# Gate weights loaded later, up weights of two expert pairs in halves, last pair reordered, final multiplications on VectorE

### What is the reference?

```python
# mixer: gate weights wx, wa are 8 blocks of 64 x 64
gate_x = sigmoid(einsum('blnc,ncd->blnd', xb, wx) + bx)
gate_a = sigmoid(einsum('blnc,ncd->blnd', xb, wa) + ba)
...
# experts: 32 of width 256, two used by each token
h = silu(einsum('td,edf->tef', xt, w1)) * einsum('td,edf->tef', xt, w3)
h = h * gates[:, :, None]
y = einsum('tef,efd->td', h, w2)
x = x + y
...
return x * rsqrt(mean(x * x, axis=-1) + EPS) * final_g
```

### Which lines change?

Four edits. (1) GpSimd issues the four loads of the gate weights after the last transposed input tile is written, rather than at the start. (2) The up weights of pair 3 and of pair 15 come in halves along the contracted dimension, each half with a semaphore of its own; pair 3's first half is asked for once the first half of pair 0's up product is done. (3) For the last pair, the down product of pair 14 is made ahead of the up product of pair 15 on TensorE, with VectorE and ScalarE in the same order, and pair 14's down weights are loaded ahead of pair 15's up weights. (4) VectorE does the last multiplication, fused with the scaling, for all five tiles.

```diff
--- before.py
+++ after.py
@@ -40,9 +40,9 @@
 CAP = 64
 NPAIR = NE // 2
 MAX_ROUNDS = -(-TOK // CAP)
-POOL_TILES = (0, 1, 2)
 NSLOT = 6
 NPM = 4
+IN_HALVES = (NSLOT // 2, NPAIR - 1)
 NR = 3
 BIG = 4096
 EPS = 1e-6
@@ -335,9 +335,11 @@
         s_xg = [sem(f"rows_gathered{i}") for i in range(2)]
         s_ys = sem("rows_scattered")
         s_w13 = [sem(f"w13_in{i}") for i in range(NSLOT)]
+        s_w13h = [sem(f"w13_half_{ab}_in") for ab in "ab"]
         s_w2 = [sem(f"w2_in{i}") for i in range(NSLOT)]
         s_tw = sem("xg_transposed")
         s_xgt = sem("xgt_ready")
+        s_ha = sem("h_half_summed")
         s_hw = sem("h_written")
         s_silu = sem("silu_done")
         s_hg = sem("h_gated")
@@ -353,7 +355,6 @@
         s_fr = sem("final_squares_summed")
         s_froot = sem("final_root_ready")
         s_frstd = sem("final_rstd_ready")
-        s_fscaled = sem("final_rows_scaled")
         s_fin = [sem(f"final_ready{i}") for i in range(NT)]
         s_out = sem("y_out")
 
@@ -397,6 +398,11 @@
 
             slot = n % NSLOT
             return r * (NE // NSLOT + (slot < NE % NSLOT)) + n // NSLOT + 1
+
+        def arrived_whole(n, r):
+
+            on_slot = [x for x in range(n % NSLOT, NE, NSLOT) if x // 2 not in IN_HALVES]
+            return r * len(on_slot) + on_slot.index(n) + 1
 
         block = ctx.enter_context(nc.Block())
 
@@ -438,6 +444,14 @@
                 for half, w in enumerate((exp_w1, exp_w3)):
                     sp.dma_start(W13[slot][:, half, :, :], w[0, e].rearrange("(p k) f -> p k f", k=KD)).then_inc(s_w13[slot], 16)
 
+            def load_w13_half(q, part):
+
+                ks = slice(KD // 2 * part, KD // 2 * (part + 1))
+                for n in (2 * q, 2 * q + 1):
+                    for two, w in enumerate((exp_w1, exp_w3)):
+                        sp.dma_start(W13[n % NSLOT][:, two, ks, :], w[0, expert(n)].rearrange("(p k) f -> p k f", k=KD)[:, ks, :]
+                                     ).then_inc(s_w13h[part], 16)
+
             def load_w2(n):
                 slot, e = n % NSLOT, expert(n)
                 sp.dma_start(W2[slot], exp_w2[0, e].rearrange("(p j) d -> p j d", j=2)).then_inc(s_w2[slot], 16)
@@ -462,16 +476,29 @@
                     for n in range(NSLOT):
                         load_w13(n)
                         load_w2(n)
-                for q in range(NPAIR - NSLOT // 2):
+
+                ahead = NSLOT // 2
+                sp.wait_ge(s_ha, r * NE + 2)
+                load_w13_half(ahead, 0)
+                sp.wait_ge(s_hw, r * NE + 2)
+                load_w13_half(ahead, 1)
+                for q in range(1, NPAIR - ahead - 1):
 
                     sp.wait_ge(s_hw, r * NE + 2 * q + 2)
                     for two in range(2):
-                        load_w13(2 * q + two + NSLOT)
-                    if q > 0:
-                        sp.wait_ge(s_yw, r * NE + 2 * q)
-                        for two in range(2):
-                            load_w2(2 * q - 2 + two + NSLOT)
-                sp.wait_ge(s_yw, r * NE + 2 * (NPAIR - NSLOT // 2))
+                        load_w13(2 * (q + ahead) + two)
+                    sp.wait_ge(s_yw, r * NE + 2 * q)
+                    for two in range(2):
+                        load_w2(2 * (q + ahead - 1) + two)
+                q = NPAIR - ahead - 1
+
+                sp.wait_ge(s_yw, r * NE + 2 * q)
+                for two in range(2):
+                    load_w2(2 * (q + ahead - 1) + two)
+                sp.wait_ge(s_hw, r * NE + 2 * q + 2)
+                load_w13_half(NPAIR - 1, 0)
+                load_w13_half(NPAIR - 1, 1)
+                sp.wait_ge(s_yw, r * NE + 2 * q + 2)
                 for n in range(NE - 2, NE):
                     load_w2(n)
 
@@ -502,11 +529,6 @@
                                pattern=[[-1, P]], channel_multiplier=1).then_inc(s_const, 1)
             chain(pool.memset(BDX[:], 0.0))
             chain(pool.memset(BDA[:], 0.0))
-            for bd, w in ((BDX, lru_wx), (BDA, lru_wa)):
-                wv = w[0].rearrange("(m two) c d -> two c m d", two=2)
-                for two in range(2):
-                    pool.dma_start(bd[64 * two:64 * two + 64, :, 64 * two:64 * two + 64], wv[two]).then_inc(s_bd, 16)
-
             st_v = state_hgrn[0].rearrange("b h d e -> b d h e")
             so_v = hgrn_s[0].rearrange("b h d e -> b d h e")
 
@@ -534,6 +556,10 @@
             pool.iota(IOI[:, 2 * NE + CAP:], [[2 * P, NT], [1, 2]], base=-BIG, channel_multiplier=2).then_inc(s_const, 1)
 
             await_ps(pool, ("xt", NT - 1, 1))
+            for bd, w in ((BDX, lru_wx), (BDA, lru_wa)):
+                wv = w[0].rearrange("(m two) c d -> two c m d", two=2)
+                for two in range(2):
+                    pool.dma_start(bd[64 * two:64 * two + 64, :, 64 * two:64 * two + 64], wv[two]).then_inc(s_bd, 16)
             load_state(0)
             load_state(1)
 
@@ -608,10 +634,6 @@
                 pool.wait_ge(s_ys, 16 * base + 16 * NPAIR)
                 pool.sem_inc(s_rdone, 1)
 
-            pool.wait_ge(s_fg, 16)
-            for n, c in enumerate(POOL_TILES):
-                pool.wait_ge(s_fscaled, n + 1)
-                pool.tensor_tensor(OUT[c], OUT[c], FGB, ALU.mult).then_inc(s_fin[c], 1)
             pool.wait_ge(s_small_out, 16 * 5)
             pool.wait_ge(s_sout[0], 16 * 4)
             pool.wait_ge(s_sout[1], 16 * 4)
@@ -797,11 +819,15 @@
             act.sem_inc(s_ya, 1)
             with act.Fori(0, rounds) as r:
                 base = r * NPAIR
-                for q in range(NPAIR):
+                for q in range(NPAIR - 1):
                     silu(q, base)
                     if q > 0:
                         y_copy(q - 1, base, r)
                     ht_copy(q, base)
+
+                y_copy(NPAIR - 2, base, r)
+                silu(NPAIR - 1, base)
+                ht_copy(NPAIR - 1, base)
                 y_copy(NPAIR - 1, base, r)
 
 
@@ -813,9 +839,6 @@
                 act.activation(OUT[c][0:n], X[0:n, c, :], ACT.Square, accum_out=SSQ[0:n, c:c + 1]).then_inc(s_fr, 1)
                 act.wait_ge(s_fr, c + 1)
                 act.activation(RSTD[0:n, c:c + 1], SSQ[0:n, c:c + 1], ACT.Sqrt, scale=1.0 / D, bias=EPSC[0:n, :]).then_inc(s_froot, 1)
-                if c in POOL_TILES:
-                    act.wait_ge(s_frstd, c + 1)
-                    act.activation(OUT[c][0:n], X[0:n, c, :], ACT.Copy, scale=RSTD[0:n, c:c + 1]).then_inc(s_fscaled, 1)
 
 
         @block.vector
@@ -1291,11 +1314,13 @@
                 xgt(0, base)
                 xgt(1, base)
                 gated(0, base)
-                for q in range(1, NPAIR):
-                    if q + 1 < NPAIR:
-                        xgt(q + 1, base)
+                for q in range(1, NPAIR - 1):
+                    xgt(q + 1, base)
                     gated(q, base)
                     y_copy(q - 1, base, r)
+
+                y_copy(NPAIR - 2, base, r)
+                gated(NPAIR - 1, base)
                 y_copy(NPAIR - 1, base, r)
 
 
@@ -1322,8 +1347,6 @@
                     n = ROWS[c - 1]
                     dve.wait_ge(s_froot, c)
                     dve.reciprocal(RSTD[0:n, c - 1:c], RSTD[0:n, c - 1:c]).then_inc(s_frstd, 1)
-                    if c - 1 in POOL_TILES:
-                        continue
                     dve.wait_ge(s_frstd, c)
                     dve.scalar_tensor_tensor(out=OUT[c - 1][0:n], in0=X[0:n, c - 1, :], scalar=RSTD[0:n, c - 1:c],
                                              in1=FGB[0:n], op0=ALU.mult, op1=ALU.mult).then_inc(s_fin[c - 1], 1)
@@ -1602,14 +1625,19 @@
             def up(q, base, r):
 
                 pe.wait_ge(s_xgt, 2 * base + 2 * q + 3)
-                for n in (2 * q, 2 * q + 1):
-                    pe.wait_ge(s_w13[n % NSLOT], 32 * arrived(n, r))
+                if q not in IN_HALVES:
+                    for n in (2 * q, 2 * q + 1):
+                        pe.wait_ge(s_w13[n % NSLOT], 32 * arrived_whole(n, r))
                 for k in range(KD):
+                    if q in IN_HALVES and k % (KD // 2) == 0:
+                        pe.wait_ge(s_w13h[k // (KD // 2)], 64 * (2 * r + IN_HALVES.index(q) + 1))
                     for two in range(2):
                         at = two * CAP
                         ins = pe.matmul(PS[2 + q % 2][at:at + CAP, :], XGT[q % 2][:, k, at:at + CAP],
                                         W13[(2 * q + two) % NSLOT][:, :, k, :], start=(k == 0), stop=(k == KD - 1),
                                         tile_position=(0, at), skip_group_check=True)
+                        if k == KD // 2 - 1:
+                            ins.then_inc(s_ha, 1)
                         if k == KD - 1:
                             ins.then_inc(s_hw, 1)
 
@@ -1661,12 +1689,15 @@
                 turn(1, base, half)
                 up(0, base, r)
                 turn_h(0, base)
-                for q in range(1, NPAIR):
-                    if q + 1 < NPAIR:
```

(7 more changed lines are left out.)

### What did one profiled run look like?

One profiled execution on the slowest core, in us unless ns is written; L12 is line 12 of the kernel. 1 busy time (PEld: TensorE's weight loads), 2 busy tenths in 40 slices (PEclk: granted clock), 3 DMA queues, 4 the chain that ended last, 5 costly groups with the idle time before them and its releaser, 6 DMA issues.

```text
span 605.0 us, 6202 instructions
## 1 busy us (share of the span) xinstructions
PE 503.8 (83%) x2320; PEld 297.0 (49%) x2320; DVE 234.5 (39%) x524; ACT 137.4 (23%) x262; POOL 71.4 (12%) x95
## 2 busy tenths in 40 slices
PE   2999999999999999999943899999688877777600
PEld 2888888646888884454542333334333333333200
DVE  3267112287598777623283211122111111110168
ACT  2311123650425718121120000110000000000233
POOL 5010000010031131000001111112110111100114
PEclk9899999999999999999975899999998888889955
DMA  8514030313034334794083399999999999998273
GB/s 288 165 36 140 0 140 0 135 43 126 15 110 161 87 109 179 304 424 179 35 347 139 99 385 423 420 420 420 419 420 419 421 420 418 421 421 365 92 283 141
DMA packets 33158, 144.72 MB, mean 239 GB/s; under 512 B 6489, under 2 KB 6661, under 8 KB 20320
## 3 DMA queue, kind: packets, MB, share of 16 engines
q1 hardware_dynamic: 25560, 126.75, 52.4%
q0 software_dynamic: 6976, 15.44, 7.8%
q10 hardware_dynamic: 592, 2.13, 0.9%
HBM read 137.49 MB, written 15.10 MB: 252 GB/s over the span
## 4 chain that ended last, share of the span: by engine, by line
PE 22%; SPq 19%; DMA 9%; DVE 6%; issue 2%; ACT 1%; DVEq 0%; POOL 0%; POOLq 0%; ACTq 0%
SPq L439 13%; PE ps L1533 9%; PE ps L1610 7%; SPq L443 6%; DMA SLOT<-in_exp_w 5%; PE ps L1634 3%; DVE X L1318 3%; DMA XS<-xn_rows,SRCI 2%; PE ps L1599 1%; DMA SLOT<-expert_rows 1%; PE ps L1572 1%; DMA expert_rows<-VR,DSTI 1%; PE ps L1343 1%; PE ps L1652 0%; DVE SLOT L1328 0%
## 5 line engine op out<-in xcount | busy, mean ns | idle before, releaser
L1351 PE MATMUL ps<-XNT,WC 128*128 128x264 f32 (+1 forms) x640 | 146.3, 388 | 5.6 <-DMA WC<-in_w_in 4.9
L1351 PEld LDWEIGHTS ps<-XNT,WC 128*128 128x128 f32 x640 | 122.4, 193 | 28.3 <-DMA WC<-in_w_in 5.3
L1266 DVE TENSOR_TENSOR BDX<-ps,BDX 128x256 f32<-128x256 f32 x16 | 6.8, 425 | 140.5 <-ACT BDX L780 140.5
L1533 PE MATMUL ps<-WC,GY 128*128 128x512 f32 x128 | 57.0, 597 | 0.4
L1610 PE MATMUL ps<-SLOT,XNT 128*64 128x512 f32 x192 | 47.3, 649 | 10.2 <-DMA SLOT<-in_exp_w 10.2
L1610 PE MATMUL ps<-WC,XNT 128*64 128x512 f32 x80 | 40.1, 660 | 10.3 <-DMA GY<-in_exp_w 10.3
L780 ACT ACTIVATE BDX<-ps 128x256 f32<-128x256 f32 x16 | 6.1, 384 | 176.4 <-PE ps L1610 176.4
L1610 PE MATMUL ps<-T,XNT 128*64 128x512 f32 x80 | 38.7, 641 | 6.8 <-DMA XRC<-in_exp_w 6.7
L1610 PE MATMUL ps<-GY,XNT 128*64 128x512 f32 x80 | 40.2, 661 | 0.0
L593 POOL DMA_INDIRECT expert_rows<-VR,DSTI x16 | 16.1, 1004 | 204.2 <-PE ps L1599 116.3
L1610 PE MATMUL ps<-XRC,XNT 128*64 128x512 f32 x80 | 38.8, 642 | 0.0
(11 more groups left out here) (271 smaller groups left out, 648.3 us busy)
## 6 DMA issues: line engine op xcount, KB each, us to landing
SLOT<-in_exp_w SPq DMA_DIRECT2D x36, 1024.0 KB, 26.2
WC<-in_exp_w SPq DMA_DIRECT2D x20, 1024.0 KB, 27.0
T<-in_exp_w SPq DMA_DIRECT2D x15, 1024.0 KB, 23.3
WC<-in_w_in SPq DMA_DIRECT2D x6, 2048.0 KB, 8.8
XRC<-in_exp_w SPq DMA_DIRECT2D x10, 1024.0 KB, 25.8
GY<-in_exp_w SPq DMA_DIRECT2D x10, 1024.0 KB, 26.1
XNT<-in_exp_w SPq DMA_DIRECT2D x5, 1024.0 KB, 30.0
WC<-in_w_out SPq DMA_DIRECT2D x2, 2048.0 KB, 7.7
```

Source lines behind the costliest of these rows:

```text
L1351: ins = pe.matmul(ps[:, 0:hi - lo], WC[:, j % 2, k, m * P:(m + 1) * P], XNT[:, k, lo:hi], start=(k == 0), stop=(k == KD - 1))
L1533: ins = pe.matmul(ps[:, :], rows, weights, start=(j == 0), stop=(j == 2 * NH - 1), skip_group_check=True)
```

### What were the times without the change?

| | before |
|---|---|
| median of 3 runs | 607.38 us |
| time of the profiled execution | 606.86 us |
| its span in the profile | 605.0 us |
| TensorE busy | 503.8 us (83%) |
| VectorE busy | 234.5 us (39%) |
| ScalarE busy | 137.4 us (23%) |
| GpSimd busy | 71.4 us (12%) |
| bytes moved by DMA | 144.72 MB, mean 239 GB/s |
| mean granted TensorE clock | 0.926 of full speed |

### Did it help?

New time over old: 0.992, so faster.

The changed kernel takes 601.57 us (median of 6 runs, 599.43 to 603.22), the kernel before 607.02 us (median of 6, 604.44 to 608.99): ratio 0.992, interval 0.9898 to 0.9942. That is some 4.9 us less by the ratio (0.008 x 607), 5.45 us by the medians; 8 us less was forecast. The execution that was profiled after is the longest of its six (603.22 us, span 601.5), so the two traces differ by only 3.5 us.

The account below looks back on a forecast made before the run. Bounds: first projection weights at the start, weight stream from the third expert pair, VectorE in the final norm. Savings 1.3 + 1 + 4.5 + 1.5 = 8.3 us gave 599.1, stated as 599.5 us, range 596.5 to 602.7.

Parts of the forecast that it names:

- Front: First microseconds: small gate-weight transfers slow the first weight chunk by about 1.4 us; moving them saves 1.3 us.
- Start of the weight stream: Pair 3's first half is asked for some 4 us earlier, closing the gap at 356 us; counted 1 us.
- End of the experts: Path after the last up weights, 15.4 us, loses 3.5 and perhaps 1 more by order and halves: 4.5 us.
- the strongest way to be slower: Last pair: TensorE's wait between halves lowers its clock, doubling 7.09 + 3.67 us; small loads' cost moves later; 609.5 us, slower 0.03.
- Final norm: Tail: without GpSimd beside them six combining steps fall from 13.7 to 7.9 us, multiplications give 4.2 back; 1.5 us left.

### Why the forecast had the direction and the range, but one term of the sum too large

The main cause, outright: the changed kernel is faster because the first projection weights arrive earlier (with the gate weights moved alone the kernel took 606.0 us, 1.5 less by its ratio; 1.9 us by the starts in eight traces) and because VectorE no longer combines rows beside GpSimd's multiplications (with that edit alone 604.84 us, 2.0 less; 1.8 us in the trace). The last pair's edit adds less than forecast: alone it took 605.07 us, 1.8 less (1.1 to 2.5), and left out of the changed kernel it costs 0.7 to 1.1 us, inside the noise. The ratios of the three edits made singly, 0.9976, 0.9967 and 0.997, multiply to 0.9913; the whole change measured 0.992. No one edit carries it. The forecast was 599.5 us (596.5 to 602.7), the time is 601.57.

**Front, forecast 1.3 us: right.** The forecast was that the small loads of the gate weights keep the DMA engines busy at a low rate, so that moving them brings the first projection weights earlier. By the kernel's text the gate blocks are 1024 pieces of 256 bytes (4 loads x 64 rows x 4 blocks). In the trace before, the queue that has them takes 23% of the engines' time from 8 to 12 us for 0.21 MB. With them moved the engines move 348 and 417 GB/s at 8 and 10 us instead of 270 and 265, and TensorE starts on the projection at 13.15 us instead of 15.58; 2.3 of these 2.4 us are left when the experts begin. The 1.5 us measured for this edit alone (0.2 to 2.7) agree with the term. That it is the size of the pieces, and not the 256 KB as such, is argued: 256 KB at 418 GB/s would take 0.6 us.

**Start of the weight stream, forecast 1 us: right in kind, size not settled.** The forecast was that pair 3's up weights, asked for by halves, close a gap in the stream. The stream for pair 3 is asked for at 338.2 instead of 344.0 us, 3.5 us earlier against pair 0's up product. But the next pair still waits for its predecessor, and the halves come slowly at first: the engines move 203 GB/s at a share of 0.97 at 344 us, where whole loads moved 418, as soon as they were under way (before the change):

```profile
346.00:350.00 4.00, 4.00 (x21) 1.47 (x22) 1.29 (x2) 0.00 (x0) 0.00 (x0) 1.00 1.00 418
```

The last down weights land 229.9 us after pair 0's up product began, against 230.3. In the changed kernel without the last pair's edit they landed after 227.9, of which 0.9 us are a first up product that met a higher clock sooner (7.82 against 8.68 us); the rest is open. No kernel had this edit alone. The ratio of the kernel with all but the last pair's edit, 0.9931, against the product of the two other edits' ratios, 0.9943, gives it some 0.7 us, less than the intervals.

**End of the experts, forecast 4.5 us: the step that failed.** The forecast was that the chain behind the last up weights, 15.4 us long, loses pair 14's down product (3.5 us) and 1 us more by the halves; that pair 15's weights then come later was named as the reason to count no more, without a price. Measured with this edit alone: the way from the landing to the last down product's end falls from 15.6 to 9.5 us, 6.1 less, but the landing is 5.3 us later, so 0.8 us are left in the experts of its trace (its time is 1.8 us less). Two things were misread.

First, the end of the stream. It was put at 557.8 us, by taking the mean DMA share of the window from 550 to 560 us, 0.78, as 7.8 us of full work. Here is what the trace of before says of the last two loads of down weights (issue, and time to landing):

```profile
L443 SPq DMA_DIRECT2D SLOT<-in_exp_w x2: 2138/2526/2915, 534.6 to 536.8; - x2
...
DMA to landing us min/median/max: 28.4/28.6/28.7
```

The last one lands near 565.5 us (536.8 + 28.7), and the last down product starts at 566.93. With that stream at most 1.4 us could be saved at all, however the products are ordered. The mean share hides it, because a last part of the load trails behind: in the changed kernel with its last pair in the old order a DMA share of 0.06 to 0.07 is still at work from 554 to 558 us, about what one engine in sixteen gives, and the last down weights land at 558.5. The Trainium skill, DMA: Bandwidth & Descriptors, section Why a DMA increments its semaphore by 16 and not by 1, says that the up to 16 engines of a load finish independently; the late landings here agree with it. No view here tells the engines apart, so which one lags stays open.

Second, the new order of loads puts 2 MB of pair 14's down weights ahead of pair 15's up weights. With the last pair's edit alone these landed 225.1 us after pair 0's up product began, against 219.8 before, and with the 2 MB left out at 219.6. This moves the end of the up product 1.8 us later, while the chain behind it gets 2.6 us shorter, not 3.5, because the gating of the last pair is no longer hidden behind a down product. Where the new order's weights were in time (the 2 MB left out), it saved 2.2 us. So most of the forecast's 4.5 us was not there to be had. How the time of the kernel with this edit alone comes to be 1.8 us shorter, where its trace gains 0.8, stays open. In the profiled execution of the changed kernel even the 0.8 is gone (235.8 us against 235.3). Its timeline and the window in it:

```profile
557.61 5.35 PE L1636 MATMUL ps<-SLOT,XNT 128*64 128x512 f32 x16 [1.97 <-DMA SLOT<-in_exp_w]
```

```profile
558.00:560.00 2.00, 2.00 (x7) 0.49 (x5) 0.00 (x0) 0.00 (x0) 0.46 (x1) 0.50 0.40 160
```

After a wait of 1.97 us for the second half the granted clock is 0.50 of full speed, the lower of the two levels (1.2 of 2.4 GHz), and the second half takes 5.35 us. With the last pair's edit alone the wait was 1.37 us, the clock stayed, and it took 3.65:

```profile
558.41 3.65 PE L1647 MATMUL ps<-SLOT,XNT 128*64 128x512 f32 x16 [1.37 <-DMA SLOT<-in_exp_w]
```

That is 1.7 us. It is a part of what the forecast named as the strongest way to be slower, a lower clock for the whole last pair; in how many of the executions it happens is not known, as one of the six was profiled. The 609.5 us given for that way don't add up: its own terms are 599.1 us, 10.8 for the doubled products and 1.3 for a front that gains nothing, 611.2 us.

**Final norm, forecast 1.5 us: right.** The forecast was that VectorE's combining steps are stretched by GpSimd's multiplications beside them, and that taking these over costs VectorE less than it frees. The last six combining steps fell from 13.7 to 7.8 us and three more multiplications on VectorE gave most of it back. Two of these six were quiet before as well (2.58 us), which the 13.7 already held. 1.8 us are left (22.4 to 20.6), and alone this edit measured 2.0 us. The Trainium skill, SBUF — State Buffer, section SBUF: two separate sides, says that a VectorE instruction with two SBUF inputs and a GpSimd one that reads SBUF exclude each other at a shared pair of ports. The traces agree: a combining step, which has two such inputs, takes 3.17 us beside GpSimd's multiplication and 1.30 us without it.

The three edits' times made singly sum to 1.5 + 2.0 + 1.8 = 5.3 us, beside 4.9 to 5.45 measured for the whole. Of the 8.3 us forecast, 2.7 are missing in the last pair's term (4.5 against 1.8); the time stayed inside the range because the range was 6 us wide and the other terms held.

### What carries over to other kernels?

When products wait for a stream of weights, look up when the last load that the stage needs has landed; the mean DMA share put that 8 us too early here. An order that shortens the chain behind the stream may lengthen the stream ahead of it: a down product moved ahead of an up product drags its weights along. Small loads at the start of a program are cheap to move behind the first big load, and a second engine beside the busy one can cost more than it takes over: here GpSimd took 3.8 us of multiplications from VectorE and stretched its steps by 5.9.

### What did the runs show of the hardware that was not expected?

- A DMA share of 0.06 to 0.07, about what one engine of sixteen gives, goes on for 4 us at the end of the weight stream (from 554 to 558 us in one trace, from 556 to 560 in another); in the first of them the last load lands at 558.5.
- The granted clock fell to 0.50 after 5.12 us of idle time (a product of 9.96 instead of 7.09 us), and in one trace after 1.97 us; it stayed at 1.00 after 1.37 us and, before the change, after 3.42 us (the row below). So idle time alone doesn't tell it, and an earlier arrival can be lost to it.
- Loads cut in halves moved as many bytes in a given time as whole ones late in the stream (409 GB/s from 545 to 550 us in the changed kernel), but 203 GB/s at a share of 0.97 from 344 to 346 us, some 6 us after the first of them was asked for. Why was not tried.

```profile
555.17 7.09 PE L1610 MATMUL ps<-SLOT,XNT 128*64 128x512 f32 x32 [3.42 <-DMA SLOT<-in_exp_w]
```
